# The reciprocal roots of two norms and of the router as a power on GpSimd

## The edit

The three kinds of reciprocal root become one power with exponent -0.5 on GpSimd, whose exponent is read from a constant column, broadcast. The router's scaling by 1/D goes into ScalarE's squares, and the early call that loads a table there loads the sigmoid's. GpSimd's clearing of the buffer `intra` in layer 1 comes behind the power.

```diff
         def _(gp):
             gp.memset(condw[:], 0.0).then_inc(ev("condw_zeroed"), 1)
             gp.memset(ones[:], 1.0).then_inc(ev("ones_set"), 1)
+            gp.memset(minus[:], -0.5).then_inc(ev("minus_set"), 1)
             gp.memset(words(extra2, 1024, 3072), 0.0).then_inc(ev("intra_zeroed"), 1)
-            for l in range(1, DEPTH):
-                filled(gp, l, "norm1")
-                gp.memset(words(extra2, 1024, 3072), 0.0).then_inc(ev("intra_zeroed"), 1)
+            minus_half = lambda n: minus[:].broadcast_to([P, n])
+            power = nc.gpsimd.tensor_tensor
+            gp.wait_ge(ev("minus_set"), 1)
+            for l in range(DEPTH):
+                taken(gp, l, "norm1")
+                power(var, var, minus_half(S), ALU.pow).then_inc(ev("power1"), 1)
+                if l:
+                    gp.memset(words(extra2, 1024, 3072), 0.0).then_inc(ev("intra_zeroed"), 1)
+                gp.wait_ge(ev("tok_var"), l + 1)
+                power(tokstat[:, 4, :], tokstat[:, 1, :], minus_half(TT), ALU.pow).then_inc(ev("tok_power"), 1)
+            gp.wait_ge(ev("var3"), 1)
+            power(var, var, minus_half(S), ALU.pow).then_inc(ev("power3"), 1)
...
-                ac.wait_ge(ev("var1"), l + 1)
-                act(rstd, var, ACT.Sqrt).then_inc(ev("root1"), 1)
...
-                        ins = act(unread[t][:, 512 * half:512 * half + 512], bank(l, f"xt{t}")[:, 512 * half:512 * half + 512], ACT.Square,
+                        ins = act(unread[t][:, 512 * half:512 * half + 512], bank(l, f"xt{t}")[:, 512 * half:512 * half + 512], ACT.Square, scale=D ** -0.5,
                                   accum_out=tokstat[:, 3 * half, t:t + 1])
                     return ins
                 half_squares(0)
-                act(spare_act[:], ones[:, 0:1], ACT.Sqrt)
+                act(spare_act[:], ones[:, 0:1], ACT.Sigmoid)
                 filled(ac, l, "rrows")
                 act(rowsT, bank(l, "rrows")[:, 0:S], ACT.Copy).then_inc(taken_of(l, "rrows"), 1)
                 half_squares(1).then_inc(ev("tok_squared"), 1)
-                ac.wait_ge(ev("tok_var"), l + 1)
-                act(tokstat[:, 2, :], tokstat[:, 1, :], ACT.Sqrt, scale=1.0 / D).then_inc(ev("tok_root"), 1)
...
-            ac.wait_ge(ev("var3"), 1)
-            act(rstd, var, ACT.Sqrt).then_inc(ev("root3"), 1)
...
-                V.tensor_scalar(var, bank(l, "norm1")[:, 0:S], 1.0 / D, EPS, ALU.mult, ALU.add).then_inc(ev("var1"), 1)
-                dv.wait_ge(ev("root1"), l + 1)
-                V.reciprocal(var, rstd).then_inc(taken_of(l, "norm1"), 1)
-                taken(dv, l, "norm1")
+                V.tensor_scalar(var, bank(l, "norm1")[:, 0:S], 1.0 / D, EPS, ALU.mult, ALU.add).then_inc(taken_of(l, "norm1"), 1)
+                dv.wait_ge(ev("power1"), l + 1)
...
-                V.scalar_tensor_tensor(out=tokstat[:, 1, :], in0=tokstat[:, 0, :], scalar=EPS * D, in1=tokstat[:, 3, :], op0=ALU.add, op1=ALU.add).then_inc(ev("tok_var"), 1)
-                dv.wait_ge(ev("tok_root"), l + 1)
-                link(V.reciprocal(tokstat[:, 4, :], tokstat[:, 2, :]))
+                V.scalar_tensor_tensor(out=tokstat[:, 1, :], in0=tokstat[:, 0, :], scalar=EPS, in1=tokstat[:, 3, :], op0=ALU.add, op1=ALU.add).then_inc(ev("tok_var"), 1)
+                dv.wait_ge(ev("tok_power"), l + 1)
...
-            dv.wait_ge(ev("root3"), 1)
-            link(V.reciprocal(var, rstd))
+            dv.wait_ge(ev("power3"), 1)
```

More of the change, by code:

```diff
@@ L285, in trunk @@
         tokstat = sb("tokstat", [P, 5, TT])
+        minus = sb("minus", [P, 1])
         spare_act = sb("spare_act", [P, 1])
@@ L335, in trunk @@
         intra = words(extra2, 1024, 3072).rearrange("p (j t) -> p j t", j=8)
-        var, rstd = ex1[:, 0:S], ex1[:, S:2 * S]
+        var = ex1[:, 0:S]
         ropetmp = ex1[:, 2 * S:2 * S + 3 * TT * 32].rearrange("p (i t n) -> p i t n", i=3, t=TT)
```

## The computation

```python
def rms_norm(x, g):
    y = x * lax.rsqrt(jnp.mean(x * x, -1, keepdims=True) + 1e-6)
    return y * g

for l in range(2):                                   # 256 tokens of width 1024
    h = rms_norm(x, norm_attn_g[l]) * (1 + scale1) + shift1
    x = x + gate1 * mixer_block(h, ...)
    h = rms_norm(x, norm_ffn_g[l]) * (1 + scale2) + shift2
    affinity = jax.nn.sigmoid(h @ router_w)          # then the choice of experts
    x = x + gate2 * moe_ffn(h, ...)
return rms_norm(x, final_norm_g)
```

## The kernel as it stood

| | |
|---|---|
| time, median of 3 | 1171.16 us (1165.5 to 1171.37) |
| time of the profiled execution | 1172.75 us |
| its span | 1170.9 us |
| TensorE matmul busy | 1048.7 us, 90% |
| VectorE busy | 394.2 us, 34% |
| ScalarE busy | 300.9 us, 26% |
| GpSimd busy | 2.7 us, 8 instructions |
| mean granted TensorE clock | 0.969 |
| mean DMA rate | 284 GB/s |

### Profiler output for the unedited kernel

The page is one execution under the profiler, slowest core; times in us unless marked ns, Lnnn a source line. Parts: engine busy times, 40 slices in busy tenths (PEclk is TensorE's granted clock), DMA queues, the critical chain, the costliest instruction groups (busy, mean ns, idle before and its releaser), DMA issues.

```text
span 1170.9 us, 15214 instructions
## 1 busy us (share of the span) xinstructions
PE 1048.7 (90%) x6224; PEld 698.4 (60%) x6224; DVE 394.2 (34%) x974; ACT 300.9 (26%) x560; POOL 2.7 (0%) x8
## 2 busy tenths in 40 slices
PE   4999999999998999869889999999999879877675
PEld 2755558888884454435457555788888545433333
DVE  2134456233214233224232436543321224222223
ACT  2232121252303232213232221333330223211112
POOL 0000000000000000000000000000000000000000
PEclk9899999999999999999989999999999979989989
DMA  9962593532547999999994329553345559999993
GB/s 369 418 240 102 214 423 124 216 144 101 226 177 317 421 413 421 421 421 421 421 419 158 144 79 391 249 216 144 106 181 216 193 213 420 421 421 421 420 421 121
DMA packets 47005, 332.66 MB, mean 284 GB/s; under 512 B 5344, under 2 KB 5600, under 8 KB 7008
## 3 DMA queue, kind: packets, MB, share of 16 engines
q1 hardware_dynamic: 46944, 331.77, 70.2%
HBM read 330.70 MB, written 1.05 MB: 283 GB/s over the span
## 4 chain that ended last, share of the span: by engine, by line
PE 67%; SPq 16%; DMA 9%; ACT 3%; DVE 3%; issue 2%; DVEq 0%
PE pair L537 17%; SPq L462 16%; PE pair L582 13%; PE pair L675 7%; DMA ring<-in_w_down 7%; PE pair L828 5%; PE pair L797 3%; PE pair L518 3%; PE pair L569 3%; PE pair L845 3%; PE pair L771 2%; PE pair L740 2%; PE pair L854 2%; DMA ring<-in_w_ada 2%; PE pair L591 2%
## 5 line engine op out<-in xcount | busy, mean ns | idle before, releaser
L537 PE MATMUL pair<-hT,ring 128*128 128x256 f32 x896 | 196.0, 380 | 0.0
L537 PEld LDWEIGHTS pair<-hT,ring 128*128 128x128 f32 x896 | 169.7, 190 | 23.9 <-issue 1.0
L582 PE MATMUL pair<-ring,hT 128*128 128x512 f32 (+1 forms) x384 | 150.9, 549 | 0.0
L582 PEld LDWEIGHTS pair<-ring,hT 128*128 128x128 f32 x384 | 70.4, 190 | 69.9 <-issue 69.8
L828 PE MATMUL pair<-ring,qT 128*32 128x512 f32 x768 | 93.7, 628 | 19.9 <-DMA ring<-in_w_gu 19.9
L797 PEld LDWEIGHTS pair<-gate,hT 128*128 128x128 f32 x640 | 79.6, 203 | 40.6 <-issue 33.9
L797 PE MATMUL pair<-gate,hT 128*128 128x128 f32 x640 | 86.8, 292 | 5.6 <-DVE gate L1437 5.6
L845 PE MATMUL pair<-ring,kT 128*32 128x512 f32 x400 | 50.4, 632 | 25.8 <-DMA ring<-in_w_down 20.4
L828 PEld LDWEIGHTS pair<-ring,qT 128*32 128x32 f32 x768 | 24.0, 113 | 81.8 <-issue 59.6
L854 PE MATMUL pair<-gate,bT 128*128 128x256 f32 x288 | 65.1, 379 | 0.0
L1475 DVE SCALAR_TENSOR_TENSOR xT<-pair,mod,xT 128x256 f32<-128x256 f32 x144 | 59.7, 477 | 7.7 <-PE pair L854 6.5
(11 more groups left out here) (279 smaller groups left out, 1190.6 us busy)
## 6 DMA issues: line engine op xcount, KB each, us to landing
ring<-in_w_gu SPq DMA_DIRECT2D x86, 1024.0 KB, 26.1
ring<-in_w_ada SPq DMA_DIRECT2D x48, 1024.0 KB, 6.9
ring<-in_w_down SPq DMA_DIRECT2D x46, 1024.0 KB, 25.9
extra<-in_w_gu SPq DMA_DIRECT2D x42, 1024.0 KB, 21.1
ring<-in_w_in SPq DMA_DIRECT2D x28, 1024.0 KB, 24.7
ring<-in_w_gates SPq DMA_DIRECT2D x24, 1024.0 KB, 13.5
extra<-in_w_down SPq DMA_DIRECT2D x18, 1024.0 KB, 17.9
ring<-in_w_branch SPq DMA_DIRECT2D x12, 1024.0 KB, 16.9
```

Source lines behind the costliest of these rows:

```text
L537: m = mm(dst[:, j * S:(j + 1) * S], w[:, k, j * P:(j + 1) * P], rhs[:, k, :], start=k == 0, stop=k == KD - 1)
L582: m = mm(dst[:, 512 * t:512 * t + n], hT[:, k, t * P:t * P + P], w[:, k, :], start=k == 0, stop=k == KD - 1)
```

## Forecast, written ahead of the run

Only layer 1's first norm and the last norm were taken to cost time on the path, with a small router gain in layer 1: 1171.2 + 1.6 - 0.6 gives 1172 us, range 1166 to 1184.

## Timing with the edit

Change in run time: +9.1%.

The changed kernel takes 1276.49 us (median of 4, 1274.33 to 1276.57) against 1170.81 us before (median of 4, 1165.5 to 1171.37). The ratio is 1.0909, with a 95% interval of 1.0876 to 1.0943: 9% slower, where 1172 us were forecast. The profiled execution took 1274.33 us, its span is 1272.2 us, against 1172.75 and 1170.9 us before, so the two traces differ by 101.3 us.

What follows compares the result with a forecast made beforehand.

Steps and rivals of the forecast that it cites:

- the size of one term: Norms' power over 128x256 on GpSimd: guessed at 3 us, 1 to 9 us possible, from a memset's 0.95 us.
- The sum's form: Layer 1's first norm and the last norm together: 2 x (3 + 0.05 - 2.23), about +1.6 us.
- its two terms: End of kernel and layer 1's first norm: at each, one power replaces root and reciprocal, 2.23 us with hand-overs.
- The first norm of layer 0 costs nothing either way: Start of layer 0: no cost, as TensorE still waits for modulation weights until about 30 us.
- The router's path: Choice of experts: at most about 0.7 us won in layer 1, 0.6 in the sum; nothing in layer 0.
- its small power: Router's power over 128x2, replacing root and small reciprocal: no more than about 0.3 us for the full gain.
- The table load: Router: the 1.28 us load between root and sigmoid moves ahead into idle time of ScalarE.
- The hand-overs: At each of the two norms on the path: 0.05 us added to the power's time in the sum.

## Review

### Why the prediction was wrong

**The main cause.** A power on GpSimd over a 128x256 tile takes 41.12 us in the changed kernel, and at three norms the kernel waits for it. Added to the kernel before on a scratch tile, it took 41.15 us alone, 20.72 us for half the columns, and 0.61 us when the operation was a multiply; with root and reciprocal put back at the norms and all else as changed, the kernel took 1168.7 us, that is, the time before (1166.8 us in the same set, ratio 1.0000, 0.9979 to 1.0021). A multiply by one in the power's place, with the same waits, cost 0.73 us each time.

**The step that failed was the size of one term.** The forecast guessed 3 us for that power, with 1 to 9 us possible, as it had only a memset of GpSimd (0.95 us for 1024 columns) to go by. It measured 14 times the guess and over four times the upper bound. The memset's rate said nothing of the operation: the multiply, at 2.4 ns a column, is within a factor of three of the memset's 0.93 ns, the power, at 159 ns, is 170 times it. The sum's form was right where its two terms lay: with 41.12 us in it, 2 x (41.12 + 0.05 - 2.23) gives +77.9 us, and the traces show +39.0 and +38.9 us at layer 1's first norm and at the last one. They are 77.9 of the 101.3 us between the two traces; the other large piece, 24.5 us, lies at the first norm of layer 0. The range came from the guess, so it was as narrow as the guess was blind: no row stood behind its upper end of 9 us for the power.

The Trainium skill, on the page "GPSIMD Engine Reference", section 3.1 (elementwise cycle accounting), puts a two-operand operation at about 2.6 cycles an element, with an addition over 2048 elements measured at 4497 ns, 2.2 ns each. The multiply here agrees with it, 0.61 us for 256; the power, also a two-operand operation, took about 70 times what that rate gives, and the measurement decides.

**"The first norm of layer 0 costs nothing either way" failed with it.** The claim read the slack rightly, TensorE waits there for modulation weights until about 30 us, but dropped its size: an operation of some 14 us would fit, and the power takes 41. With the router's power kept and only this norm's power added, the kernel went from 1168.7 to 1197.7 us. A slack is a number, and "either way" holds only up to it. Runs and traces together add up: 1168.7 + 29.0 + 2 x 39.0 is 1275.7 us, and 1276.5 was measured.

**The router's path was read rightly, its small power was not.** The gain was put at 0.6 us, at most 0.7, in layer 1, if the power over two columns took no more than 0.3 us, and at nothing in layer 0. That power took 0.70 us, and TensorE's wait for the choice of experts fell by 0.3 us, 3.92 to 3.63. That was too little to be measured: the kernel with this part alone had a ratio of 1.0000 (0.9979 to 1.0021). The table load, forecast to move ahead, vanished; it is off the path either way.

**The hand-overs are as small as forecast, or nearly.** 0.05 us were taken for those of a norm; between variance, power and scaling the trace has 0.09 and 0.03 us.

**What the waiting did not give back.** During the powers the weight ring fills up, and then nothing is left to fetch: after the norm of layer 1, from 667.4 to 684.0 us, the DMA share is 0.00, where before it was 0.74 in the first 16 us of that stage. No gain from that head start is seen: TensorE is busy in all of the first 96 us behind the norm in both kernels, and the stretch between the first matmul on h in layer 0 and the next norm is 0.2 us longer after, not shorter (564.7 us, against 562.8 to 564.5 in the four traces of kernels with root and reciprocal at layer 0). The stretch from layer 1's first matmul on h to the last variance is 1.3 us shorter than in the trace before, but that is no gain of the waiting. The 64 matmuls that open it take 16.16 us after 43 us of idle TensorE, at a mean granted clock of 0.87 over 16 us. In the five traces of kernels with root and reciprocal at that norm, where TensorE idled 4 to 5 us, they take 15.74 to 17.11 us at 0.81 to 0.89, and the whole stretch 556.5 to 558.6 us, with 557.3 in the changed kernel.

**Not tried.** Whether the power is as slow on VectorE, what GpSimd does inside it, and why 16 partitions take as long as 128 stay open.

### What to carry to other kernels

Before an operation is moved to another engine, its price per element there must be known for that operation; neither a memset nor a multiply of the same engine stands for it. GpSimd's power costs 0.159 us for each column of a tile plus some 0.35 us, with 16 partitions as with 128: tolerable for a statistic of two columns (0.70 against 0.37 us for root and reciprocal, repaid here by the table load that left the path), and ruinous for a row of 256 statistics that stand alike in all partitions. A slack found next to a change has to be written down in microseconds and compared with the worst price, not only with the likely one.

### What the runs showed of the hardware

- GpSimd's power in float32: 0.70, 5.42, 20.72 and 41.12 us for 2, 32, 128 and 256 columns of 128 partitions, 42.44 us for 256 columns of 16 partitions; the same for exponents -0.5 and 1, for a broadcast column and a full tile, and for the values tried. The first call in an execution (41.12 us from 15.61 us on) is no slower than the later ones.
- GpSimd's multiply over 128x256: 0.61 us with a broadcast column, 0.73 us with a full tile as second operand, 0.86 us against a constant (this one beside a product of VectorE, 2.23 us instead of 2.02).
- 194 us of GpSimd's work left the kernel's time as it was (ratio 1.0001, 0.9978 to 1.0024). In the one trace with it, VectorE's busy time was 0.6 us longer in the first 200 us, 83.18 against 82.48 to 82.60 us. Two products of VectorE over 128x1792 hold nearly all of it, 2.23 and 2.43 us instead of 2.02 and 2.03, beside GpSimd's multiply against a constant and the start of its power over 16 partitions; beside the powers over 128 partitions one product took 0.06 us longer and the others no longer. The Trainium skill, "GPSIMD Engine Reference", section 8 (key points), says that GpSimd shares its SBUF interfaces with VectorE and names contention with VectorE instructions, those with two inputs in SBUF among them; the trace agrees for these two products, and shows next to nothing of it beside the powers over 128 partitions.
- TensorE after idle time: 64 matmuls over 128x256 took 16.14 and 16.71 us after 28 us of idle (mean granted clock 0.87 and 0.83 over 16 us), and 15.74 to 15.77 us after 1 us of idle (0.89). In the first 4 us of these 16 the granted clock was 0.50, the lower level of 1.2 GHz, after the long idle, and 0.57 to 0.67 after the short one.
